# Norm statistics taken while the products run, on shifted tiles; the first two weight blocks of a stage taken in step

## What was changed

The residual scale (`ALPHA`, `res`) moves into `Apply`, which leaves scaled x behind. While the output tiles of a layer-norm stage come in, the mean over the first two tiles is taken and GpSimd subtracts it from every tile (a shift); squares and sums are then taken on shifted tiles as each arrives. At the end the rest of the mean comes from one product, the variance from the sum of squares less the square of that rest, and the reciprocal root from Ln and Exp on ScalarE in place of Sqrt and a reciprocal on VectorE. VectorE subtracts the rest from tiles 0 to 2, GpSimd from tiles 3 to 7 at the start of the next stage. The RMS norms take their squares in the same way, without a shift. The loop of the FFN's down products is written out, and its residual is added straight from PSUM. `products_pair` runs the first two weight blocks of a stage in step. The diff, cut to its core (the mixer's and the second part's stages call the same functions):

```diff
+    def products_pair(self, pe, out0, out1, xh, xl, ready):
+        c = self.core
+        pe.wait_ge(self["lo_done"], 2)
+        for k in range(DT + LAG):                     # LAG = 3
+            for h, out, t in ((0, out0, k), (1, out1, k - LAG)):
+                if not 0 <= t < DT:
+                    continue
+                w = slice(t * P, (t + 1) * P)
+                if h == 0:
+                    pe.wait_ge(ready, t + 1)
+                pe.matmul(out, c.whi[:, h, w], xh[:, t], start=t == 0, stop=False)
+                pe.matmul(out, c.whi[:, h, w], xl[:, t], start=False, stop=False)
+                mm = pe.matmul(out, c.wlo[:, h, w], xh[:, t], start=False, stop=t == DT - 1)
+                if t == DT - 1:
+                    mm.then_inc(self["slot_used"], 1)
...
 class Norm:
+    def pe_shift(self, pe):
+        pe.wait_ge(ph["s1_done"], 1)
+        pe.matmul(c.ps[:, 6], c.k["ones"], self.xsum[:], start=True, stop=True).then_inc(ph["shift_sum"], 1)
     def pe(self, pe):
         if self.layer:
-            pe.wait_ge(ph["xsum_done"], DT + 1)
-            pe.matmul(c.ps[:, 6], c.k["ones"], self.xsum[:], start=True, stop=True).then_inc(ph["mean_done"], 1)
-        for j in range(DT // 2):
-            pe.wait_ge(ph["pair_done"], j + 1)
-            pe.matmul(c.ps[:, 7], c.k["ones"], self.sq[:, 2 * j % 4], start=j == 0, stop=j == DT // 2 - 1).then_inc(ph["sq_used"], 1)
+            pe.wait_ge(ph["s1_done"], 6)
+            pe.matmul(c.ps[:, 6], c.k["ones"], self.xsum[:], start=True, stop=True).then_inc(ph["rest_sum"], 1)
+        pe.wait_ge(ph["sqacc_done"], DT - 1)
+        pe.matmul(c.ps[:, 7], c.k["ones"], self.sqsum[:], start=True, stop=True).then_inc(ph["sq_sum"], 1)
+    def act_shift(self, act):
+        act.wait_ge(ph["shift_sum"], 1)
+        act.activation(c.dneg[:], c.ps[:, 6], ACT.Copy, scale=-0.5 / P).then_inc(ph["shift_done"], 1)
+    def act_tile(self, act, t):
+        for k in self.plan.squares.get(t, ()):
+            act.wait_ge(self.x_done, k + 1)
+            if self.layer:
+                act.wait_ge(ph["xc_done"], self.plan.shifted(k))
+            if k >= 2:
+                act.wait_ge(ph["sqacc_done"], max(1, k - 2))
+            act.activation(self.sq[:, k % 2], c.x[:, k], ACT.Square).then_inc(ph["sq_done"], 1)
     def act(self, act):
+        if self.layer:
+            act.wait_ge(ph["rest_sum"], 1)
+            act.activation(c.dneg[:], c.ps[:, 6], ACT.Copy, scale=-1.0 / D).then_inc(ph["dneg_done"], 1)
+            act.wait_ge(ph["dneg_done"], 1)
+            act.activation(self.tmp[:], c.dneg[:], ACT.Square).then_inc(ph["dsq_done"], 1)
+            act.wait_ge(ph["var_done"], 1)
+            act.activation(self.tmp[:], self.tmp[:], ACT.Ln, bias=c.eps_ln).then_inc(ph["ln_done"], 1)
+        else:
+            act.wait_ge(ph["sq_sum"], 1)
+            act.activation(self.tmp[:], c.ps[:, 7], ACT.Ln, scale=1.0 / D, bias=c.eps_rms).then_inc(ph["ln_done"], 1)
+        act.activation(c.rstd[:], self.tmp[:], ACT.Exp, scale=-0.5).then_inc(ph["rstd_done"], 1)
+    def pool(self, pool):
+        pool.wait_ge(ph["shift_done"], 1)
+        for t in self.plan.order:
+            if t < 2 or t in self.plan.late:
+                pool.wait_ge(self.x_done, t + 1)
+            pool.tensor_tensor(c.x[:, t], c.x[:, t], c.dneg[:], ALU.add).then_inc(ph["xc_done"], 1)
+    def before_sum(self, dve, t):
+        if self.layer and t >= 2 and t not in self.plan.late:
+            dve.wait_ge(self.ph["xc_done"], self.plan.shifted(t))
+    def dve_tile(self, dve, t):
...
     def dve(self, dve):
         if self.layer:
-            dve.wait_ge(ph["mean_done"], 1)
-            for t in range(DT):
-                dve.scalar_tensor_tensor(c.x[:, t], c.ps[:, 6], -1.0 / D, c.x[:, t], ALU.mult, ALU.add).then_inc(ph["xc_done"], 1)
...
-        dve.reciprocal(c.rstd[:], self.std[:]).then_inc(ph["rstd_done"], 1)
+            dve.wait_ge(ph["dneg_done"], 1)
+            center(0)
+            dve.wait_ge(ph["dsq_done"], 1)
+            dve.wait_ge(ph["sq_sum"], 1)
+            dve.scalar_tensor_tensor(self.tmp[:], c.ps[:, 7], 1.0 / D, self.tmp[:], ALU.mult, ALU.subtract).then_inc(ph["var_done"], 1)
+            for t in range(1, EARLY):                 # EARLY = 3
+                center(t)
...
 class Apply:
+    def pool(self, pool):
+        for t in range(EARLY, DT):
+            pool.tensor_tensor(c.x[:, t], c.x[:, t], c.dneg[:], ALU.add).then_inc(self.ph["apply_ctr"], 1)
     def dve(self, dve):
             if t < DT:
+                if self.layer and t >= EARLY:
+                    dve.wait_ge(ph["apply_ctr"], t - EARLY + 1)
                 dve.scalar_tensor_tensor(self.dst(t), c.x[:, t], c.par[:, self.g + t:self.g + t + 1], c.rstd[:],
...
 def ffn_phase(...):
+        plan = Plan({2: (0, 1), 3: (2, 3), 4: (4,), 5: (5,), 6: (6,), 7: (7,)}, {4: (3, 4), 5: (5,), 6: (6,), 7: (7,)}, late=(2,))
             def _(pe):
+                def down(t):
+                    if t >= 2:
+                        pe.wait_ge(ph["res_done"], t - 1)
+                    for a in range(2):
+                        n = UP + 2 * t + a
+                        ph.products(pe, n // 4, n % 4, c.ps[:, 4 + t % 2], hh, hl, 11 * a, 11, a == 0, a == 1)
+                        if layer and t == 2 and a == 0:
+                            norm.pe_shift(pe)
-                up(0)
+                ph.products_pair(pe, c.ps[:, 0], c.ps[:, 1], c.xh, c.xl, ph["xl_done"])
+                up(0, first=2)
...
-                with pe.Fori(0, DOWN // 4) as j:
-                    down(j)
+                for t in range(DT):
+                    down(t)
             def _(dve):
+                def down(t):
+                    last = t >= DT - 2
+                    for a in range(2):
+                        n = UP + 2 * t + a
+                        if a == 1:
+                            dve.wait_ge(ph["slot_used"], n + 1)
+                            norm.before_sum(dve, t)
+                            dve.scalar_tensor_tensor(c.x[:, t], c.ps[:, 4 + t % 2], half, c.x[:, t], ALU.mult, ALU.add).then_inc(ph["res_done"], 1)
+                        if n == UP + DOWN - 1:
+                            norm.dve_tile(dve, t)
+                        ph.lo(dve, n // 4, n % 4, SLOT, last)
+                        if a == 1 and t < DT - 1:
+                            norm.dve_tile(dve, t)
```

More of the change, by code:

```diff
@@ L253, in __init__ @@
         self.rstd = self.at("rstd", [P, SEQ], F32, A_WORK + 96 * KB)
+        self.dneg = self.at("mean_rest", [P, SEQ], F32, A_WORK + 90 * KB)
+        self.ab = self.par[:, 80:80 + DT]
         self.sides = [self.side(ctx, name) for name in "ab"]
@@ L347, in products, with keep_clock @@
         mm.then_inc(self["slot_used"], 1)
+    def products_pair(self, pe, out0, out1, xh, xl, ready):
[13 more added lines that the diff above has]
+                    mm.then_inc(self["slot_used"], 1)
+def keep_clock(c, pe, bank, n):
+    for _ in range(n):
+        pe.matmul(c.ps[:, bank], c.kb["ident"], c.kb_all[:, 0:SEQ], start=True, stop=True, skip_group_check=True)
 def setup_phase(c, following):
@@ L378, in setup_phase, with __init__, shifted @@
         ph.end()
-NORM_SEMS = "xsum_done mean_done xc_done sq_done pair_done sq_used std_done rstd_done"
-APPLY_SEMS = "xg_done x_done xh_done xl_done"
-class Norm:
[L390 to L393, removed]
+NORM_SEMS = "s1_done shift_sum shift_done xc_done sq_done sqacc_done rest_sum dneg_done dsq_done sq_sum var_done ln_done rstd_done ctr_done"
+APPLY_SEMS = "xg_done x_done xh_done xl_done ab_done apply_ctr"
+EARLY = 3
+class Plan:
+    def __init__(self, squares, sums=None, late=()):
+        self.squares, self.sums, self.late = squares, sums or {}, late
+        self.order = [0, 1] + [t for t in range(2, DT) if t not in late] + list(late)
+    def shifted(self, t):
+        return self.order.index(t) + 1
+class Norm:
+    def __init__(self, ph, c, x_done, layer, plan):
+        self.ph, self.c, self.x_done, self.layer, self.plan = ph, c, x_done, layer, plan
+        self.tmp = c.at(f"{ph.name}_var", [P, SEQ], F32, A_WORK + 88 * KB)
+        self.sq = c.at(f"{ph.name}_sq", [P, 2, SEQ], F32, A_WORK + 92 * KB)
+        self.sqsum = c.at(f"{ph.name}_sqsum", [P, SEQ], F32, A_WORK + 98 * KB)
         self.xsum = c.rstd
+    def pe_shift(self, pe):
+        ph, c = self.ph, self.c
+        pe.wait_ge(ph["s1_done"], 1)
+        pe.matmul(c.ps[:, 6], c.k["ones"], self.xsum[:], start=True, stop=True).then_inc(ph["shift_sum"], 1)
     def pe(self, pe):
@@ new lines, in dve_tile @@
+    def dve_tile(self, dve, t):
+        ph, c = self.ph, self.c
+        if self.layer:
+            if t == 1:
+                dve.wait_ge(self.x_done, 2)
+                dve.tensor_tensor(self.xsum[:], c.x[:, 0], c.x[:, 1], ALU.add).then_inc(ph["s1_done"], 1)
+            for k in self.plan.sums.get(t, ()):
+                dve.wait_ge(self.x_done, k + 1)
```

(151 more changed lines are left out.)

52 lines of the change are left out of this document (14 added, 38 removed).

## What the kernel has to compute

```python
def layer_norm(x, g, b):
    mu = mean(x); var = mean(square(x - mu))
    return (x - mu) * rsqrt(var + LN_EPS) * g + b
def rms_norm(x, g):
    return x * rsqrt(mean(x * x) + RMS_EPS) * g

for l in range(2):                                   # first part
    x = layer_norm(A * x + 0.5 * swiglu(x, ...), ln1) # FFN of 2816
    x = layer_norm(A * x + hybrid_mixer(x, ...), ln2)
    x = layer_norm(A * x + 0.5 * swiglu(x, ...), ln3)
h = rms_norm(x, norm1)                               # second part
x = x + (gated Mamba-2 and RG-LRU mixer of h) @ w_out
x = x + swiglu(rms_norm(x, norm2), ...)
out = rms_norm(x, norm_f)
```

## Baseline

| | us |
|---|---|
| median of 3 timed runs | 3942.65 (3937.88 to 3943.02) |
| the profiled execution's own time | 3976.39 |
| its span in the trace | 3974.6 |
| TensorE products busy | 3586.9 (90%) |
| VectorE busy | 1781.4 (45%) |
| ScalarE busy | 1450.7 (37%) |
| GpSimd busy | 48.9 (1%) |
| mean granted TensorE clock | 0.938 of full speed |

### One profiled run, no edit

The page is one execution under the profiler, slowest core; times in us unless marked ns, Lnnn a source line. Parts: engine busy times, 40 slices in busy tenths (PEclk is TensorE's granted clock), DMA queues, the critical chain, the costliest instruction groups (busy, mean ns, idle before and its releaser), DMA issues. The chain is left out here.

```text
span 3974.6 us, 44781 instructions
## 1 busy us (share of the span) xinstructions
PE 3586.9 (90%) x16200; PEld 2815.6 (71%) x16200; DVE 1781.4 (45%) x2970; ACT 1450.7 (37%) x2379; POOL 48.9 (1%) x44
## 2 busy tenths in 40 slices
PE   7999989988999899988998899958888897889998
PEld 6887757766888688866667688836766675677886
DVE  3333358444333433344763433355655436534333
ACT  4322425353332432242545332244544325323322
POOL 0000020000000000001000000000000000000000
PEclk9999998788999899999898999979999998899999
DMA  3332310002332233221001233201121121222331
GB/s 135 95 104 76 102 41 1 1 27 69 99 102 89 65 95 104 91 88 55 1 1 38 68 96 104 86 29 49 54 65 54 59 85 61 74 75 85 97 103 65
DMA packets 73728, 276.78 MB, mean 70 GB/s; under 512 B 10368, under 2 KB 11904, under 8 KB 72832
## 3 DMA queue, kind: packets, MB, share of 16 engines
q1 hardware_dynamic: 73600, 275.12, 21.5%
HBM read 272.99 MB, written 2.10 MB: 69 GB/s over the span
## 5 line engine op out<-in xcount | busy, mean ns | idle before, releaser
L344 PE MATMUL ps<-xh,whi 128*128 128x512 f32 x2880 | 1149.6, 399 | 166.5 <-DVE xl L485 70.5
L345 PE MATMUL ps<-xl,whi 128*128 128x512 f32 x2880 | 1134.8, 394 | 0.0
L346 PE MATMUL ps<-xh,wlo 128*128 128x512 f32 x2880 | 1133.6, 394 | 0.0
L316 DVE TENSOR_TENSOR wlo<-raw,whi 128x1024 fp32r<-128x1024 f32 (+2 forms) x464 | 602.3, 1298 | 1062.0 <-ACT whi L312 1061.9
L344 PEld LDWEIGHTS ps<-xh,whi 128*128 128x128 f32 x2880 | 548.9, 191 | 311.5 <-issue 142.2
L312 ACT ACTIVATE whi<-raw 128x1024 fp32r<-128x1024 f32 (+2 forms) x464 | 515.0, 1111 | 496.2 <-PE ps L346 488.4
L346 PEld LDWEIGHTS ps<-xh,wlo 128*128 128x128 f32 x2880 | 549.0, 191 | 116.4
L345 PEld LDWEIGHTS ps<-xl,whi 128*128 128x128 f32 x2880 | 550.3, 191 | 113.2 <-issue 2.4
L344 PE MATMUL ps<-ffn_hh,whi 128*128 128x512 f32 x880 | 345.6, 393 | 12.6 <-DVEq L610 12.6
L346 PE MATMUL ps<-ffn_hh,wlo 128*128 128x512 f32 x880 | 344.7, 392 | 0.0
L345 PE MATMUL ps<-ffn_hl,whi 128*128 128x512 f32 x880 | 344.6, 392 | 0.0
(11 more groups left out here) (327 smaller groups left out, 3936.7 us busy)
## 6 DMA issues: line engine op xcount, KB each, us to landing
raw<-in_ffn_up SPq DMA_DIRECT2D x216, 512.0 KB, 3.5
raw<-in_ffn_down SPq DMA_DIRECT2D x80, 704.0 KB, 4.0
raw<-in_mix_in SPq DMA_DIRECT2D x40, 512.0 KB, 3.5
raw<-in_ssm_in SPq DMA_DIRECT2D x40, 512.0 KB, 3.6
raw<-in_lru_in SPq DMA_DIRECT2D x20, 512.0 KB, 3.7
raw<-in_mix_out SPq DMA_DIRECT2D x16, 512.0 KB, 3.2
raw<-in_ssm_out SPq DMA_DIRECT2D x12, 512.0 KB, 3.6
raw<-in_lru_out SPq DMA_DIRECT2D x8, 640.0 KB, 3.9
```

The source lines that it names most:

```text
L316: dve.tensor_tensor(self.core.wlo[:, u % HALF, 0:width], self.core.raw[:, u, 0:width], self.core.whi[:, u % HALF, 0:width].bitcast(F32), A ...
L344: pe.matmul(out, c.whi[:, h, w], xh[:, k0 + k], start=first and k == 0, stop=False)
L345: pe.matmul(out, c.whi[:, h, w], xl[:, k0 + k], start=False, stop=False)
L346: mm = pe.matmul(out, c.wlo[:, h, w], xh[:, k0 + k], start=False, stop=last and k == nk - 1)
```

## Expected

TensorE was taken as the bound nearly everywhere except in the nine norms, where it waits for a chain between engines. Savings of 66 + 27 + 16 less 7 made about 102 us, giving 3840 us, between 3805 and 3880.

## On the chip

New time over old: 0.9833, so faster.

The changed kernel takes 3875.57 us, the kernel before 3941.12 us over its runs: 65.6 us less. The ratio is 0.9833, with a 95% interval of 0.9813 to 0.9852. The forecast was 3840 us, 102 us less. (One timed run of the changed kernel, 6643 us at a mean granted clock of 0.819, is left out of the ratio; the other three have a median of 3874.49 us.)

A forecast was written before the change was run, and what follows sets the result against it.

The forecast's parts named there:

- The forecast was 7.5: Layer-norm gap, last product to first scaling: one chain and the barrier remain, 7.5 us in place of 18.8.
- six layer norms: Gaps at the layer norms: 11 us saved in each of six, 66 us.
- three RMS norms: RMS-norm gaps: 9 to 10 us saved at each of two, about 8 at the program's end, 27 us in all.
- stays hidden: Stage openings: GpSimd's subtraction is under the pace at which VectorE asks for tiles, so it adds no time.
- two weight blocks in step: Seven stage openings: both blocks end some 13 us after the start instead of 16, about 2.3 us each, 16 us.
- 1.27 us a tile: GpSimd's subtraction: its time per tile, also far under a down tile's 15 us.
- the two engines' slowing each other: Seven output stages: GpSimd and VectorE slow each other, TensorE stalls, 16 us each, about 3952 us; chance of slower 0.03.
- The shift products: Added TensorE work: six products of 1.1 us each, costing 7 us.
- The written-out loops: Seven output stages: in the slower case these loops stall TensorE, part of 16 us each; chance of slower 0.03.

## Looking back

### Why the forecast had the side right and the size too large

The main cause of the 65.6 us is that the norm statistics left the gap between stages. From the last product of a stage to the first scaling of the next one the change takes 7.8 us instead of 18.8 (21.3 after the mixer's output); where the loop over the layers begins its second pass it takes 12.0 instead of 22.0. The forecast was 7.5. The six layer norms give 69.7 us by the traces (forecast 66), and the three RMS norms 26 us (forecast 27): 9.0 ahead of the last FFN, 7.0 at the end of the program and 10.0 in the second part's head. That last figure meets the forecast partly by luck: the statistics there give 8.1, four ScalarE table loads of 1.28 us that are gone from the end of the chain (one is left, at its start) give some 5, which the forecast didn't have, and slower scaling ahead of them takes some 3 back.

The step that failed was the opening, the time from a stage's first scaling to the end of its first two weight blocks (48 products). The forecast said that GpSimd's subtraction "stays hidden", being under VectorE's pace, and that two weight blocks in step would save 16 us at seven openings. Instead the seven openings became 17.0 us longer by the traces, a miss of 33 us and the largest by far. GpSimd was indeed done in time; but while it ran, VectorE's operations took 1.75 us in place of 0.75. So tiles came late, and in the first layer's mixer, the first opening behind a norm, TensorE began 5.3 us after the first scaling instead of 2.4, waited again after three products, and was at 1.2 GHz for 9 us after its first product instead of 3.8. Both blocks were done 21.8 us after the first scaling instead of 17.6. One opening of the same trace shows it the other way round: where the loop begins its second pass GpSimd started 3.5 us ahead of VectorE, fewer VectorE operations fell beside it, and the opening took 18.0 us. GpSimd's own price was also missed: the forecast's 1.27 us a tile is what the subtraction takes with VectorE idle (1.26), and beside VectorE all but the first of five took 1.71. It was in time all the same, as VectorE had subtracted from three tiles beforehand.

This was tested. With VectorE subtracting for all tiles, and GpSimd idle, VectorE's operations took 0.75 us again, the openings 15.5 to 16.6 us, and the kernel 3862.6 us, 11.9 less than the change's 3874.5, although 2.0 to 2.6 us were added to each set of statistics. The seven openings were then 12.2 us shorter than in the kernel before, not 17.0 longer, so GpSimd's work beside VectorE costs 29 us in them. With five GpSimd additions put back, into a spare tile on which no scaling waited, VectorE's operations took 1.5 us, the openings were 21.1 us longer in sum and the fastest execution 22.1 us. So it is the two engines' working at once that costs, not a wait for a result. The two blocks in step were worth 9.6 us by the timed runs with GpSimd idle, and 12.4 by the traces, or 1.4 to 2.1 an opening. The forecast booked 2.3, though its own 13 us in place of 16 would be 3. In the change as it stands that gain is more than eaten.

The forecast named the two engines' slowing each other as the way to the other side, but at the output stages and not at the openings, and dropped it with "Nothing in the rows points there". The trace of the kernel before did point there, in rows that the forecast didn't use. In the stage that rotates queries and keys (rope) GpSimd works beside VectorE, and these are two VectorE operations of the same size there, by form (count, busy us, mean ns, idle before), from the kernel before:

```profile
L897 DVE TENSOR_TENSOR mix_h<-rope_sin,rope_cos 128x512 f32<-128x512 f32 x24 | 28.4, 1181 | 0.8
L894 DVE TENSOR_TENSOR rope_sin<-ps,consts_sb 128x512 f32<-128x512 f32 x24 | 16.3, 679 | 2.1 <-PE ps L808 2.1
```

The one that reads both inputs from SBUF takes 1181 ns in the mean, the one that reads one of them from PSUM 679. GpSimd makes the difference, not the operation: in the timeline of the same stage the first of them takes 0.69 us with GpSimd idle and 1.26 us beside it, the second 0.68 us beside it.

```profile
562.80 0.69 DVE L897 TENSOR_TENSOR mix_h<-rope_sin,rope_cos 128x512 f32<-128x512 f32 x1
...
563.41 0.68 DVE L894 TENSOR_TENSOR rope_sin<-ps,consts_sb 128x512 f32<-128x512 f32 x1
563.57 1.26 POOL L881 TENSOR_TENSOR rope_cos<-mix_h,consts_sb 128x512 f32<-128x512 f32 x1 [10.72 <-DVE mix_h L897]
564.13 1.26 DVE L897 TENSOR_TENSOR mix_h<-rope_sin,rope_cos 128x512 f32<-128x512 f32 x1
```

The scaling and the low half both read two tiles from SBUF. The Trainium skill, on the page "GPSIMD Engine Reference", section Specifications, says that GpSimd's way into SBUF is shared with VectorE and that VectorE instructions with two SBUF inputs contend for it. The traces agree: 1.75 us against 0.75 for two SBUF inputs, 679 ns beside GpSimd for one.

The shift products were forecast to cost 7 us. TensorE does spend 1.0 us on each, but the four FFN bodies between an opening and the last product, 352.4 to 352.6 us before, are 352.1 after. So something else in the new loop gives it back; which part of it was not run alone. The written-out loops cost nothing that shows.

By the traces the terms sum to 77 us: 69.7 + 26 - 17.0, less 1.5 for small changes elsewhere. That is 25 under the forecast: 33 for the openings and 1.5 for the small changes, against some 10 that the statistics and the shift products came out better. The timed runs give 65.6, and the 12 us between are not located. All four traces of the kernel before hold at least one spell at 1.2 GHz in the attention stages and run at 3975 us or above; without these spells they would come to 3952 to 3958. Of twelve other executions of that kernel seven took 3938 to 3945 us and five 3951 to 3999. What the change is worth thus depends on the executions that it is compared with.

The granted clocks of whole executions suggest what the 12 us are. Two executions of the kernel before that took 3938 us had a mean granted clock of 0.948 and 0.949 of full speed. With the two levels 1.2 and 2.4 GHz that is some 400 to 410 us at the lower one, where the first trace of that kernel (0.938) has 491, 58 of them in its spell. The 23 to 33 us that are left would cost 9 to 13 us at the spell's own price, 22.5 us for 58. This is an estimate, and no trace shows where they lie.

### What to carry to other kernels

Work that moves from a gap to the time under the products is worth the whole chain that it leaves, and such a chain can be costed well by counting its links. An engine that helps is not free because it finishes in time: before GpSimd is given elementwise work on SBUF, look in the trace for VectorE operations with two SBUF inputs that run at that moment, and compare their mean with that of the same operation elsewhere. Where they coincide on the critical path, giving the work back to VectorE ahead of a barrier can be the better choice, as it was here by 12 us.

### What the runs showed of the hardware that was not expected

VectorE pays more, but GpSimd pays too. While both work in an opening, VectorE's operations take 1.75 us instead of 0.75, and GpSimd's subtractions 1.71 instead of 1.26; about one VectorE operation falls to each of GpSimd's. The first line is such a subtraction. The second holds the first two in the opening of the loop's second pass, beside an idle VectorE, 2.48 us together:

```profile
401.86 1.72 POOL L551 TENSOR_TENSOR x<-x,mean_rest 128x512 f32<-128x512 f32 x1
...
1275.69 2.48 POOL L551 TENSOR_TENSOR x<-x,mean_rest 128x512 f32<-128x512 f32 x2 [69.33 <-POOLq L298]
```

Beside the products the same subtraction took 1.28 to 1.30 us in 30 of 48 cases. The longest, 2.75 us, began just behind a VectorE operation of 1.63 us with two inputs in SBUF. The line gives the shortest, the median and the longest in ns:

```profile
L491 POOL TENSOR_TENSOR x<-x,mean_rest x48: 1277/1295/2746, 318.8 to 2460.7; 128x512 f32<-128x512 f32 x48
```

A late stream of tiles also meets a slower TensorE. In the first opening behind a norm TensorE was at 1.2 GHz for 9 us after its first product when a wait of 1.6 us followed its first three products, for 5.5 us with GpSimd idle and VectorE subtracting for all tiles, and for 3.8 us in the kernel before.

TensorE's granted clock can fall to half for some 60 us in the middle of dense work. In the first layer's attention of the kernel before the clock is 0.54 over the 63.5 us of this window, with TensorE busy for 63.1 of them; at the same place the changed kernel shows 1.00.

```profile
706.50:770.00 63.50, 63.13 (x237) 44.03 (x237) 26.26 (x127) 17.21 (x61) 0.00 (x0) 0.54 0.00 1
```

Such a spell costs 20 to 23 us by the length of the stage. So a single profile of this kernel can mislead by a third of the effect that was measured, and stages have to be compared one by one.
